# Modulation and projection weights of a two-block transformer kernel stored in HBM item by item

## The chip, the cores and the metric

The kernel runs on one core of one Trainium2 chip. The metric is the device time of one execution in microseconds (us), the median of several runs. Everything the kernel reads lies in the chip's HBM when it starts; how the host arranges the arrays there is outside the measured time.

## The reference

Two transformer blocks over one sequence of 512 tokens of width 1024, in float32. Cut to what the changed arrays feed:

```python
# first block
mod = silu(c) @ ada_w + ada_b                       # 1024 x 6144
shift1, scale1, gate1, shift2, scale2, gate2 = split(mod, 6)
h = rms_norm(x, norm1_g) * (1 + scale1) + shift1
z = h @ w_in                                        # 1024 x 3328
att = dilated_mixture_attention(q(z), k(z), v(z))
rw = rwkv7_bidirectional(token_shift(z[..., 3 * A:]), ...)
x = x + gate1 * (concatenate([att, rw]) @ w_out)    # 1024 x 1024
h2 = rms_norm(x, norm2_g) * (1 + scale2) + shift2
q = h2 @ w_query                                    # 1024 x 2048
...                                                 # 128 of 16384 one-neuron experts per token, gathered
x = x + gate2 * ff
# second block, with its own modulation from c_2 and ada_w2
x = x + gate_m * (hybrid_mixer(h @ w_in2) @ w_out2) # 1024 x 3856, 1024 x 1024
x = x + gate_f * hierarchical_moe(h)                # 32 experts
return rmsnorm(x, norm_final)
```

## The kernel before

All activations are held turned, `[128 partitions, 8, 512 tokens]`, the 1024 features as 8 blocks (`KD = 8`) of 128 partitions (`P`). A weight of 1024 rows is brought in by column slices, its "items": one item of 512 columns is 2 MB and lies in SBUF as `[128, 8, 512]`, so a partition holds 8 pieces of 512 floats, one of each block of 128 rows. In HBM the weight is stored as the reference has it, row by row; the 8 pieces of a partition lie 128 rows apart, and each is 512 floats, 2 KB, long.

Two helpers issue these loads. `Modulation.load` (L294) brings the 24 items of `ada_w` and `ada_w2` (12 each, L298) into 3 slots of `mod_w`; `on_vector` (L301) then multiplies each by the activated condition vector with ten VectorE instructions (L310, L313, L315), and `on_tensor` (L317) sums over partitions by four one-column matmuls (L320). `WeightRing.load` (L216) brings the 26 items of all projections (7 of `w_in`, 2 of `w_out`, 4 of `w_query`, 11 of `w_in2`, 2 of `w_out2`) into 3 slots of `weight_slots` (`RING = 3`, L222). Slot and order are fixed by hand: an item is issued when the item three before it is used up.

```python
src = self.core.dram["ada_w" if n < 12 else "ada_w2"][:, n % 12 * S:(n % 12 + 1) * S]
eng.dma_start(self.w[:, n % self.SLOTS, :, :], src.rearrange("(k p) n -> p k n", p=P))
```

The program is a row of stages, each a block of instruction streams for the five engines, with a barrier between blocks. The first ones are what the change bears on:

- `stage_load` (L257): SyncE's queue (SPq) issues `vec` (the vectors, the conditions among them) and the first three items of `mod_w`. ScalarE's queue (ACTq) issues `ident`, `ones` and `headones` (64 KB each); ScalarE waits for these three and for `vec`, and makes `cond` (L274). The block ends with that.
- `stage_front` (L388): SPq issues `x` (from `xT`, 2 MB, L410), item 3 of `mod_w` when item 0 is used, the first projection item, three more of `mod_w` and five more projection items. VectorE works off modulation items 0 to 3 (`NEEDED = 4`), which give the first shift and scale; beside it ScalarE squares `x` (L453), TensorE sums the squares (L423), and ScalarE makes the root (L455, L457). When both the scale (L329, L336) and the root are there, VectorE writes the normalised rows (L474), ScalarE adds the shift (L460), and TensorE multiplies (L438), 12 units of 8 matmuls, with one modulation item between units. From here on the loads of `mod_w` are issued from ACTq, one behind each evacuated unit.
- `stage_shifted` (L893): 14 more units (L923) with the last modulation items between them, then attention (L730 onwards), the RWKV scan, and `stage_project` for `w_out` and `w_query`, which splits weights and rows into upper and lower parts (L535, L588, L622) and multiplies in three terms (L662).
- From 797 to 2116 us the gathered experts: GpSimd gathers rows of 8 KB (the array `uv` has 2048 floats a row, L1736), VectorE and TensorE work them off. Then the second block: `stage_project` for `w_in2` and `w_out2`, the mixer, and the mixture of experts, whose weights already lie in HBM in pieces of 8 KB for each partition, as does `att_bias`.

`inputs_to_dram` arranges the arrays on the host, and `build` cuts the projection weights into items.

Of the kernel before, what the change touches and what calls it, by code (L numbers as in the profile page):

```python
# [25 lines left out]
P = 128  # L26
S = 512
TT = S // P
D = 1024
KD = D // P  # L30
# [33 lines left out]
RC = 64  # L64
RLEVELS = [2, 4, 8, 16, 32]
MIX_LEVELS = [1, 2, 4, 8, 16, 32]


def constant_tables():
# [36 lines left out]
    out["ret_total"] = paired(lambda g: np.broadcast_to(np.where(np.arange(S // RC) > 0, g ** float(RC), 0.0), (HD, S // RC)))  # L106
    out["mix_picks"] = np.stack([eye_small] + [small[m] for m in MIX_LEVELS], 1).astype(np.uint32)

# [90 lines left out]
RING = 3  # L199


class WeightRing:
# [7 lines left out]
        self.used = core.ctx.enter_context(core.nc.semaphore("weight_used"))  # L210

    def view(self, i):
        n = self.items[i].shape[1]
        return self.slots[:, i % RING, 0:KD * n].rearrange("p (k n) -> p k n", k=KD)

    def load(self, sp, upto):  # L216

        while self.issued < min(upto, len(self.items)):
            i = self.issued
            if i >= RING:  # L220
                sp.wait_ge(self.used, i - RING + 1)
            sp.dma_start(self.view(i), self.items[i].rearrange("(k p) n -> p k n", p=P)).then_inc(self.loaded[i % RING], 16)  # L222
            self.issued += 1

    def arrived(self, pe, i):
# [13 lines left out]
def allocate(core):  # L239

    nc = core.nc
    core.x = core.sb("x", [P, KD, S])
    core.vec = core.sb("vec", [P, NVEC])
    core.ident = core.sb("ident", [P, P])
    core.ones = core.sb("ones", [P, P])
    core.headones = core.sb("headones", [P, P])
    core.cond = core.sb("cond", [P, 2 * KD])
    core.mod = core.sb("mod", [P, 12 * KD])
    core.gain = core.sb("gain", [P, 4 * KD])
    core.root = core.sb("root", [P, S])  # L250

    core.h_rows = nc.dram_tensor("h_rows_kept", (S, D), F32, kind="Internal").ap()
    core.answered = nc.dram_tensor("answered", (2 * S, D), F32, kind="Internal").ap()
# [23 lines left out]
class Modulation:  # L277
# [14 lines left out]

    def load(self, eng, upto):
        for n in range(self.issued, min(upto, self.ITEMS)):  # L294
            src = self.core.dram["ada_w" if n < 12 else "ada_w2"][:, n % 12 * S:(n % 12 + 1) * S]
            if n >= self.SLOTS:
                eng.wait_ge(self.acc_ready, n - self.SLOTS + 1)
            eng.dma_start(self.w[:, n % self.SLOTS, :, :], src.rearrange("(k p) n -> p k n", p=P)).then_inc(self.loaded[n % self.SLOTS], 16)  # L298
            self.issued = n + 1

    def on_vector(self, dve, n):  # L301
# [75 lines left out]
def tiles_of(core, first, plan):  # L377

    found = []
    for i, (kind, evac) in enumerate(plan):  # L380
        n = core.ring.items[first + i].shape[1]
        if kind == "T":
            found.append((kind, [(f, min(P, n - f * P), S, evac[f]) for f in range(-(-n // P))]))
        else:
            found.append((kind, [(t, P, n, evac) for t in range(TT)]))
    return found
# [93 lines left out]
def stage_project(core, first, plan, rhs, only_dve=False, norm=None, root=None, router=None, start=None):  # L480

    nc, ring = core.nc, core.ring
    items = tiles_of(core, first, plan)
    CH = 4
    BANKS = 4
# [338 lines left out]
def inputs_to_dram(inputs):  # L826

    a = {k: np.asarray(v) for k, v in inputs.items()}
    cols = []
    for name, n in VEC_COLS:  # L830
        flat = a[name].reshape(-1)
        if name in ("q_norm_g", "k_norm_g"):
            flat = np.tile(flat, 2)
        cols.append(flat.reshape(n, P).T)
    rows = lambda name: a[name][0]
    dram = {"vec": np.concatenate(cols, 1), "xT": a["x"][0].T, "positions": a["positions_2"]}
    for name, src in (("ada_w", "ada_w"), ("ada_w2", "w_ada_2"), ("w_in", "w_in"), ("w_in2", "w_in_2"), ("w_out", "w_out"),
                      ("w_out2", "w_out_2"), ("w_query", "peer_w_query"), ("g_up", "g_up"), ("wa2", "gla_wa2_2")):
        dram[name] = rows(src)

    gate_up = np.concatenate([rows("expert_w_gate_2"), rows("expert_w_up_2")], 2)
    experts = np.concatenate([w.reshape(N_EXPERTS, -1, P, w.shape[2]).transpose(0, 2, 1, 3).reshape(N_EXPERTS * P, -1)
                              for w in (gate_up, rows("expert_w_down_2"))], 1)
    for u in range(MOE_UNITS):
        dram[f"experts{u}"] = experts[:, u * MOE_UNIT:(u + 1) * MOE_UNIT]
    dram["decay_up"] = np.concatenate(list(rows("w_decay_up")), 1)
    dram["a_up"] = np.concatenate(list(rows("a_gate_up")), 1)
    dram["keys"] = np.concatenate([rows("peer_sub_keys1").T, rows("peer_sub_keys2").T], 1)
    dram["uv"] = np.concatenate([rows("peer_u"), rows("peer_v")], 1)
    dram["router_w"] = np.concatenate([rows("router_group_w_2"), rows("router_expert_w_2")], 1)  # L850
    dram["router_b"] = np.concatenate([rows("router_group_b_2"), rows("router_expert_b_2")])[None]
    dram.update(constant_tables())
    return {k: np.ascontiguousarray(v) for k, v in dram.items()}


def build(nc, dram, out):
    with ExitStack() as ctx:
        core = Core(nc, dram, ctx)
        cuts = lambda w, widths: [w[:, sum(widths[:i]):sum(widths[:i + 1])] for i in range(len(widths))]
        IN1 = [512, 512, 512, 512, 512, 512, 256]  # L860
        IN2 = [384] * 8 + [256, 256, 272]
        core.ring = WeightRing(core, cuts(dram["w_in"], IN1) + cuts(dram["w_out"], [512] * 2)
                               + cuts(dram["w_query"], [512] * 4) + cuts(dram["w_in2"], IN2)
                               + cuts(dram["w_out2"], [512] * 2))
        allocate(core)
        mixed = core.sb("mixed", [P, KD, S])
        first_block(core, 0, mixed)
        second_block(core, 13, mixed, out)
        core.give_back()


def first_block(core, first, mixed):
    with ExitStack() as st:
        zr = core.sb("zr", [P, 14, S], ctx=st)
        with ExitStack() as s2:
            qk = core.sb("qk", [P, KD, S], ctx=s2)
            v = core.sb("v", [P, TT, S], ctx=s2)
            h = mixed
            with ExitStack() as s3:
                m = Modulation(core, s3)  # L880
                stage_load(core, m)
                stage_front(core, first, [("T", [copy_to(lambda f: qk[:, f, :])] * 4), ("T", [copy_to(lambda f: qk[:, 4 + f, :])] * 4),
                                                  ("N", copy_to(lambda t: v[:, t, :]))], h, m)
                stage_shifted(core, first + 3, h, zr, qk, m)
            stage_attention(core, qk, v, mixed)
        stage_rwkv(core, zr, mixed)
    stage_residual(core, first + 7, mixed, core.mod[:, 16:24])
    stage_peer(core, first + 9, mixed)
# [1237 lines left out]
def stage_mixer(core, zt, zg, v, mixed, lent):  # L2126
# [10 lines left out]
    nc, bank = core.nc, core.bank  # L2137
    NC, NL = S // RC, len(MIX_LEVELS)
    GATED, GLA, RET, UNITS = 3, 3, 4, 7
# [6 lines left out]
    with ExitStack() as st:  # L2146
# [67 lines left out]
        with nc.Block() as block:  # L2214
# [132 lines left out]
            def _(pool):  # L2347
                def first_halves(g, l):
                    m = MIX_LEVELS[l]
                    pool.wait_ge(summed, 2 * g + 1)  # L2350
                    if l >= 3:
                        pool.wait_ge(q_ready, NL * g + l - 2)
                        pool.wait_ge(k_ready, NL * g + l - 2)
                    elif g >= 1:
                        pool.wait_ge(q_ready, NL * (g - 1) + l + 4)
                        pool.wait_ge(k_ready, NL * (g - 1) + l + 4)
                    pool.tensor_tensor(columns(dec[l % 3], m, 0), middle(g, m), columns(cum[g % 2], m, 0), ALU.subtract).then_inc(lower, 1)

                def keys_at(g, l):
                    m = MIX_LEVELS[l]  # L2360
                    pool.wait_ge(dec_raised, NL * g + l + 1)
                    if NL * g + l >= 2:
                        before, at = divmod(NL * g + l - 2, NL)
                        pool.wait_ge(scored, score_no(before, at + 1, 1 if before == GLA else 0) + 1)
                    pool.tensor_tensor(columns(km[l % 2], m, 0), columns(k_of(g), m, 0), columns(dec[l % 3], m, 0), ALU.mult).then_inc(k_ready, 1)
# [37 lines left out]
            def _(dve):  # L2403
# [15 lines left out]
                def second_halves(g, l):  # L2419
                    m = MIX_LEVELS[l]  # L2420
                    if l >= 3:
# [7 lines left out]
                def queries_at(g, l):  # L2429
                    m = MIX_LEVELS[l]  # L2430
                    dve.wait_ge(dec_raised, NL * g + l + 1)
# [945 lines left out]
```

## Time and profile before

| | |
|---|---|
| median of 3 runs | 2894.83 us (2894.01 to 2900.89) |
| profiled execution, first to last instruction (span) | 2893.0 us |
| its own time outside the span | not recorded; the median of the runs is 1.8 us above the span |
| TensorE busy | 2394.9 us (83%) |
| VectorE busy | 1588.5 us (55%) |
| ScalarE, GpSimd busy | 1003.4 us (35%), 959.1 us (33%) |
| DMA | 770 MB in 174634 packets, mean 266 GB/s |

Busy time says how much work an engine had, not where the kernel waited. The page's line of 40 slices (72 us each) shows that stages differ: DMA is full in the first two slices and from about 800 to 2116 us, and nearly idle in between. A change to transfers is worth something only where an engine on the path waits for a transfer, so waits and the timeline of the first slice are the views to read.

### The profile page before, as it was taken

What the parts mean: (1) busy time and instruction counts of PE and PEld (TensorE: products, weight loads), DVE (VectorE), ACT (ScalarE), POOL (GpSimd) and SP (SyncE); (2) the same over time, 40 slices, a digit from 0 to 9 for tenths busy, and PEclk for the clock granted to TensorE, in tenths of its full rate; (3) what the DMA queues carried; (4) which work ended last, traced back from release to release, by engine and by line L of the source; (5) the groups of instructions that cost most, each with busy time, mean ns of one, the idle gap of its engine ahead of it and who ended that gap; (6) DMA issues with size and microseconds to landing.
All of it is one profiled execution on the core that took longest, in us unless ns stands there. A gap on an engine that the chain in (4) does not pass through costs nothing. (4 is left out here: it accounts for less than half of the span.)

```text
span 2893.0 us, 45416 instructions
## 1 busy us (share of the span) xinstructions
PE 2394.9 (83%) x17102; PEld 1380.4 (48%) x17102; DVE 1588.5 (55%) x3618; ACT 1003.4 (35%) x2571; POOL 959.1 (33%) x765
## 2 busy tenths in 40 slices
PE   6998979987998777777777777777779969889996
PEld 3544679975754222322233223232258758643333
DVE  6665465634566666767676666666543284420002
ACT  2122633333333333333333333332343342433433
POOL 0000021112146555555555555455520053123331
PEclk9999989998999999999999999999999966889998
DMA  9942100012079999999999999999942210369994
GB/s 374 372 170 76 55 13 4 5 56 96 31 296 420 420 420 418 417 413 417 413 416 415 413 413 415 415 413 411 416 176 87 95 40 2 122 243 361 378 356 174
DMA packets 174634, 770.12 MB, mean 266 GB/s; under 512 B 33728, under 2 KB 51792, under 8 KB 95056
## 3 DMA queue, kind: packets, MB, share of 16 engines
q0 software_dynamic: 87552, 545.34, 46.1%
q1 hardware_dynamic: 68176, 183.94, 17.1%
q10 hardware_dynamic: 18688, 37.95, 3.6%
q8 instruction: 135, 2.21, 0.3%
q14 instruction: 83, 0.68, 0.1%
HBM read 815.37 MB, written 16.78 MB: 288 GB/s over the span
## 5 line engine op out<-in xcount | busy, mean ns | idle before, releaser
L2086 PE MATMUL bank<-weight_slots,diagonals 128*128 128x512 f32 x1024 | 488.2, 620 | 158.6 <-ACT diagonals L2029 156.6
L1968 DVE SCALAR_TENSOR_TENSOR weight_slots<-weight_slots,h_rows 128x1024 f32<-128x1024 f32 x320 | 392.0, 1225 | 247.3 <-DMA weight_slots<-in_uv,expert_idx 245.7
L1736 POOL DMA_INDIRECT weight_slots<-in_uv,expert_idx x320 | 402.5, 1258 | 356.8 <-PE bank L2086 275.5
L2086 PE MATMUL bank<-expert_rows,first_scores 128*128 128x512 f32 x768 | 371.4, 621 | 144.8 <-ACT first_scores L2029 140.9
L2086 PEld LDWEIGHTS bank<-weight_slots,diagonals 128*128 128x128 f32 x1024 | 189.4, 195 | 449.0 <-ACT diagonals L2029 256.0
L1736 POOL DMA_INDIRECT expert_rows<-in_uv,expert_idx x192 | 282.7, 1473 | 314.0 <-PE bank L2086 182.5
L2018 ACT ACTIVATE expert_act<-expert_dot 128x2 f32<-128x2 f32 x256 | 52.0, 203 | 846.1 <-DVE weight_slots L1968 613.0
L1968 DVE SCALAR_TENSOR_TENSOR expert_rows<-expert_rows,h_rows 128x1024 f32<-128x1024 f32 x192 | 235.1, 1225 | 154.1 <-DMA expert_rows<-in_uv,expert_idx 151.0
L2086 PEld LDWEIGHTS bank<-expert_rows,first_scores 128*128 128x128 f32 x768 | 138.6, 193 | 369.4 <-ACT first_scores L2029 232.8
L588 DVE TENSOR_TENSOR w_lo<-weight_slots,w_hi 128x384 fp32r<-128x384 f32 (+3 forms) x152 | 99.1, 658 | 189.5 <-ACT w_hi L535 189.4
L662 PE MATMUL bank<-rhs_hi,w_lo 128*128 128x512 f32 (+1 forms) x440 | 175.6, 399 | 33.2 <-POOL rhs_lo L622 18.0
L662 PE MATMUL bank<-rhs_lo,w_hi 128*128 128x512 f32 (+1 forms) x440 | 174.7, 397 | 0.0
L662 PE MATMUL bank<-rhs_hi,w_hi 128*128 128x512 f32 (+1 forms) x440 | 174.5, 397 | 0.0
L535 ACT ACTIVATE w_hi<-weight_slots 128x384 fp32r<-128x384 f32 (+3 forms) x152 | 83.5, 553 | 210.0 <-PE bank L662 208.2
L3334 DVE TENSOR_TENSOR hidden<-hidden,bank 128x256 f32<-128x256 f32 x24 | 10.1, 421 | 242.2 <-ACT hidden L3191 242.2
L2023 ACT ACTIVATE expert_weight<-expert_act,expert_gate 128x1 f32<-128x1 f32 x512 | 122.9, 287 | 8.4
L2086 PE MATMUL bank<-weight_slots,first_scores 128*128 128x512 f32 x256 | 121.3, 596 | 0.0
L1028 POOL MEMSET lora<- 64x1024 f32 x1 | 0.9, 946 | 339.1 <-POOLq L710 339.1
L662 PEld LDWEIGHTS bank<-rhs_hi,w_lo 128*128 128x128 f32 (+1 forms) x440 | 84.2, 191 | 55.0 <-POOL rhs_lo L622 36.6
L3092 PE MATMUL bank<-expert_w,tokens_turned 128*64 128x512 f32 x448 | 104.2, 600 | 0.7 <-ACT tokens_turned L3185 0.7
L923 PE MATMUL bank<-mixed,weight_slots 128*128 128x512 f32 x224 | 102.3, 612 | 0.6 <-PEq L405 0.3
L313 DVE SCALAR_TENSOR_TENSOR mod_acc<-mod_w,cond,mod_acc 128x512 f32<-128x512 f32 x144 | 97.4, 745 | 0.0
(536 smaller groups left out, 4111.8 us busy)
## 6 DMA issues: line engine op xcount, KB each, us to landing
expert_w<-in_experts SPq DMA_DIRECT2D x55, 1024.0 KB, 12.1
expert_w_more<-in_experts SPq DMA_DIRECT2D x41, 1024.0 KB, 10.5
mod_w<-in_ada_w ACTq DMA_DIRECT2D x17, 2048.0 KB, 11.4
mod_w<-in_ada_w SPq DMA_DIRECT2D x7, 2048.0 KB, 16.1
weight_slots<-in_w_in SPq DMA_DIRECT2D x6, 2048.0 KB, 17.6
weight_slots<-in_w_in SPq DMA_DIRECT2D x8, 1536.0 KB, 6.5
att_bias<-in_att_bias SPq DMA_DIRECT2D x8, 1024.0 KB, 6.1
weight_slots<-in_w_out SPq DMA_DIRECT2D x4, 2048.0 KB, 8.7
```

Of the source, the lines that this page charges most:

```text
L313: dve.scalar_tensor_tensor(out=a, in0=w, scalar=c, in1=a, op0=ALU.mult, op1=ALU.add).then_inc(self.weighed, 1)
L535: act.activation(w_hi[:, c % CH, 0:w.shape[2]], w[:, k, :], ACT.Copy).then_inc(w_upper, 1)
L588: dve.tensor_tensor(w_lo[:, c % CH, 0:w.shape[2]], w[:, k, :], w_hi[:, c % CH, 0:w.shape[2]].bitcast(F32), ALU.subtract).then_inc(w_split, 1)
L662: mm = pe.matmul(out, a, b, start=k == 0 and j == 0, stop=k == KD - 1 and j == 2)
L923: mm = pe.matmul(core.bank[u % NB][:, :], w[:, k, (u % 4) * P:(u % 4) * P + P], h[:, k, :], start=k == 0, stop=k == KD - 1)
L1736: pool.indirect_dma_start(self.rows[n % self.SLOTS], None, self.core.dram["uv"], bass.IndirectOffsetOnAxis(self.idx[:, t, column:column + ...
L1968: dve.scalar_tensor_tensor(out=u, in0=u, scalar=1.0, in1=hN[:, t, :], op0=ALU.mult, op1=ALU.mult, accum_out=dot[:, j:j + 1]).then_inc(dott ...
L2018: act.activation(act_out[:, j:j + PAIR], dot[:, j:j + PAIR], ACT.Gelu).then_inc(gelued, 1)
L2023: act.activation(weight[:, j + i:j + i + 1], act_out[:, j + i:j + i + 1], ACT.Identity, scale=gates[:, t, column + i:column + i + 1]).then ...
L2086: mm = pe.matmul(bank[2 * (t % 2) + half][:, :], diag[j], rows[j][:, D + half * S:D + half * S + S], start=column == 0, stop=column == HK - 1)
L3092: mm = pe.matmul(gate_up_bank[n % 2][mine(half), :], tok[:, n % 2, k, mine(half)], both[half][:, k % HALF * S:k % HALF * S + S], start=k = ...
L3334: dve.tensor_tensor(hid[:, :], hid[:, :], gate_up_bank[n % 2][:, D_EXPERT:], ALU.mult).then_inc(r.hidden_ready, 1)
```

## The change

The host stores every item as one array `[128, 8 * columns]`, with a partition's 8 pieces side by side. A load's source and destination are then one run per partition: 16 KB for an item of 512 columns, 12 KB for 384, 8 to 8.5 KB for 256 and 272. Each projection item becomes an HBM array of its own (26 in place of 5), the modulation weights become two arrays `[12, 128, 4096]`. Bytes, slots, instructions, their order and every wait stay the same; `xT` keeps its pieces of 2 KB.

```diff
+RING_ITEMS = [("w_in", [512] * 6 + [256]), ("w_out", [512] * 2), ("w_query", [512] * 4), ("w_in2", [384] * 8 + [256, 256, 272]), ("w_out2", [512] * 2)]
+def in_partitions(w):
+    return w.reshape(KD, P, w.shape[1]).transpose(1, 0, 2).reshape(P, KD * w.shape[1])
...
-        n = self.items[i].shape[1]
+        n = self.items[i].shape[1] // KD
...
-            sp.dma_start(self.view(i), self.items[i].rearrange("(k p) n -> p k n", p=P)).then_inc(self.loaded[i % RING], 16)
+            sp.dma_start(self.view(i), self.items[i].rearrange("p (k n) -> p k n", k=KD)).then_inc(self.loaded[i % RING], 16)
...
-            src = self.core.dram["ada_w" if n < 12 else "ada_w2"][:, n % 12 * S:(n % 12 + 1) * S]
+            src = self.core.dram["ada_w" if n < 12 else "ada_w2"][n % 12, :, :]
...
-            eng.dma_start(self.w[:, n % self.SLOTS, :, :], src.rearrange("(k p) n -> p k n", p=P)).then_inc(self.loaded[n % self.SLOTS], 16)
+            eng.dma_start(self.w[:, n % self.SLOTS, :, :], src.rearrange("p (k n) -> p k n", k=KD)).then_inc(self.loaded[n % self.SLOTS], 16)
...
+    for name, src in (("ada_w", "ada_w"), ("ada_w2", "w_ada_2")):
+        dram[name] = np.stack([in_partitions(w) for w in np.split(rows(src), 12, 1)])
+    source = {"w_in": "w_in", "w_in2": "w_in_2", "w_out": "w_out", "w_out2": "w_out_2", "w_query": "peer_w_query"}
+    for name, widths in RING_ITEMS:
+        for i, n in enumerate(widths):
+            dram[f"{name}_{i}"] = in_partitions(rows(source[name])[:, sum(widths[:i]):sum(widths[:i]) + n])
```

SPq's instructions at the start of the program before (a name says destination<-source, then partitions and the free dimensions of the transfer; "x3" is three in a row):

```order
L265 DMA vec<-in_vec 128x230
L298 DMA mod_w<-in_ada_w 128x8x512 x3
L261 UNCONDITIONAL_BRANCH
L406 UNCONDITIONAL_BRANCH
L162 ISA
L410 DMA x<-in_xT 128x8x512
L298 DMA mod_w<-in_ada_w 128x8x512
L222 DMA weight_slots<-in_w_in 128x8x512
L298 DMA mod_w<-in_ada_w 128x8x512 x3
L222 DMA weight_slots<-in_w_in 128x8x512 x5
```

The same place now:

```order
L273 DMA vec<-in_vec 128x230
L306 DMA mod_w<-in_ada_w 128x4096 x3
L269 UNCONDITIONAL_BRANCH
L414 UNCONDITIONAL_BRANCH
L170 ISA
L418 DMA x<-in_xT 128x8x512
L306 DMA mod_w<-in_ada_w 128x4096
L230 DMA weight_slots<-in_w_in 128x4096
L306 DMA mod_w<-in_ada_w 128x4096 x3
L230 DMA weight_slots<-in_w_in 128x4096 x5
```

No instruction changes its place; the 50 weight loads go from eight pieces for each partition to one run.

## Rows read from the trace of the kernel before

**Rows 1.** Waits of the whole span that a DMA ended: total us, times, longest us
```profile
DVE weight_slots L1968 <- DMA weight_slots<-in_uv,expert_idx: 245.7, 307, 1.8
...
DVE mod_acc L310 <- DMA mod_w<-in_ada_w: 28.4, 5, 9.5
ACT mixed L453 <- DMA x<-in_xT: 17.7, 1, 17.7
...
ACT cond L274 <- DMA headones<-in_headones: 4.3, 1, 4.3
```

**Rows 2.** Line 662, projection matmuls of the later stages: what their idle time waited for
```profile
its engine sat idle before it (us, times) until:
  POOL rhs_lo L622: 54.5, 6
  DVE w_lo L588: 15.2, 2
```

**Rows 3.** Timeline of the first 42 us: start, us, engine, line [idle before <-releaser]
```profile
1.20 4.78 SPq L298 DMA_DIRECT2D mod_w<-in_ada_w  x3
...
7.86 0.21 ACT L274 ACTIVATE cond<-vec 128x16 f32<-128x16 f32 x1 [4.28 <-DMA headones<-in_headones]
8.39 2.90 SPq L410 DMA_DIRECT2D x<-in_xT  x1
9.55 0.88 DVE L310 TENSOR_SCALAR mod_acc<-mod_w,cond 128x512 f32<-128x512 f32 x2 [9.55 <-DMA mod_w<-in_ada_w]
...
15.05 0.87 DVE L310 TENSOR_SCALAR mod_acc<-mod_w,cond 128x512 f32<-128x512 f32 x2
...
25.42 0.69 DVE L315 TENSOR_TENSOR mod_acc<-mod_acc 128x512 f32<-128x512 f32 x1
25.79 4.27 ACT L453 ACTIVATE mixed<-x 128x512 f32<-128x512 f32 x8 [17.72 <-DMA x<-in_xT]
...
31.23 0.88 DVE L310 TENSOR_SCALAR mod_acc<-mod_w,cond 128x512 f32<-128x512 f32 x2 [5.12 <-DMA mod_w<-in_ada_w]
...
36.12 0.69 DVE L315 TENSOR_TENSOR mod_acc<-mod_acc 128x512 f32<-128x512 f32 x1
...
38.17 0.17 DVE L336 SCALAR_TENSOR_TENSOR gain<-mod,vec 128x8 f32<-128x8 f32 x1
...
38.92 0.63 ACT L457 ACTIVATE root<-root 128x512 f32<-128x512 f32 x1
39.67 5.39 DVE L474 SCALAR_TENSOR_TENSOR mixed<-x,gain,root 128x512 f32<-128x512 f32 x8 [1.33 <-ACT root L457]
...
41.32 22.54 PE L438 MATMUL bank<-mixed,weight_slots 128*128 128x512 f32 x48 [3.40 <-ACT mixed L460]
```

**Rows 4.** Windows: stretch, busy us by engine, granted clock, DMA share, GB/s (last column)
```profile
core 0: us, PE busy (x) PEld busy (x) DVE busy (x) ACT busy (x) POOL busy (x), PEclk, DMA share, GB/s
...
9.50:41.30 31.80, 15.49 (x48) 10.00 (x49) 23.99 (x41) 8.91 (x14) 0.00 (x0) 1.00 1.05 387
41.30:100.00 58.70, 58.53 (x162) 28.18 (x163) 44.65 (x74) 8.69 (x14) 0.00 (x0) 0.97 1.05 387
100.00:135.00 35.00, 34.70 (x108) 17.08 (x106) 25.31 (x41) 2.88 (x5) 0.00 (x0) 1.00 1.01 370
...
1000.00:1200.00 200.00, 150.18 (x323) 59.10 (x321) 138.24 (x359) 66.46 (x219) 103.83 (x80) 0.97 1.01 420
1200.00:1400.00 200.00, 150.22 (x335) 60.00 (x336) 137.54 (x350) 66.32 (x214) 107.12 (x80) 0.99 1.01 413
```

**Rows 5.** The timeline of TensorE: one unit and the next one's start
```profile
111.84 7.11 PE L438 MATMUL bank<-weight_slots,mixed 128*128 128x512 f32 x16
118.79 0.95 PE L320 MATMUL bank<-ones,mod_acc 128*128 128x1 f32 x8
119.60 7.11 PE L438 MATMUL bank<-weight_slots,mixed 128*128 128x512 f32 x16
```

**Rows 6.** DMA issues: count, KB each, median us from issue to landing
```profile
att_bias<-in_att_bias SPq DMA_DIRECT2D x8, 1024.0 KB, 6.1
...
ident<-in_ident ACTq DMA_DIRECT2D x1, 64.0 KB, 2.3
ones<-in_ones ACTq DMA_DIRECT2D x1, 64.0 KB, 4.9
headones<-in_headones ACTq DMA_DIRECT2D x1, 64.0 KB, 6.2
```

More of the change, by code:

```diff
@@ L380, in tiles_of @@
     for i, (kind, evac) in enumerate(plan):
-        n = core.ring.items[first + i].shape[1]
+        n = core.ring.items[first + i].shape[1] // KD
         if kind == "T":
@@ L836, in inputs_to_dram @@
     dram = {"vec": np.concatenate(cols, 1), "xT": a["x"][0].T, "positions": a["positions_2"]}
-    for name, src in (("ada_w", "ada_w"), ("ada_w2", "w_ada_2"), ("w_in", "w_in"), ("w_in2", "w_in_2"), ("w_out", "w_out"),
-                      ("w_out2", "w_out_2"), ("w_query", "peer_w_query"), ("g_up", "g_up"), ("wa2", "gla_wa2_2")):
+    for name, src in (("g_up", "g_up"), ("wa2", "gla_wa2_2")):
         dram[name] = rows(src)
+    for name, src in (("ada_w", "ada_w"), ("ada_w2", "w_ada_2")):
[4 more added lines that the diff above has]
+            dram[f"{name}_{i}"] = in_partitions(rows(source[name])[:, sum(widths[:i]):sum(widths[:i]) + n])
     gate_up = np.concatenate([rows("expert_w_gate_2"), rows("expert_w_up_2")], 2)
@@ L858, in build @@
         core = Core(nc, dram, ctx)
[L859 to L864, printed above, removed]
+        core.ring = WeightRing(core, [dram[f"{name}_{i}"] for name, widths in RING_ITEMS for i in range(len(widths))])
         allocate(core)
```

## The prediction, made before the change was run

> **What bounds the kernel now.** The change touches nothing but how weight transfers are cut, so I read first the waits that a DMA ended, over the whole span [rows 1]. The large one, 245.7 us, is VectorE waiting for gathered expert rows; these are other arrays, and they stay as they are. Of the changed transfers only `mod_w` appears, 28.4 us in 5 waits. `weight_slots` loaded by SyncE appears nowhere: the projections of the later stages sat idle for GpSimd (54.5 us) and VectorE (15.2 us) and never for a weight [rows 2].
>
> So I read the timeline of the first 42 us [rows 3]. VectorE starts at 9.55 when item 0 of `mod_w` lands, needs 5.5 us for an item (9.55 to 15.05), finishes three by 26.11 (25.42 + 0.69), and then waits 5.12 us for item 3, which lands at 31.23. Its fourth sum ends at 36.81 (36.12 + 0.69), and the scale stands 1.53 us later, at 38.34. Beside it runs a second chain: `x` lands at 25.79, is squared, summed and rooted, and the root stands at 39.55 (38.92 + 0.63). The later of the two, the root, by 1.2 us, starts the normalised rows at 39.67, and TensorE starts the first projection at 41.32.
>
> From there on TensorE is the bound: busy 58.53 of 58.70 us up to 100 and 34.70 of 35.00 up to 135 [rows 4]. The DMA engines are full beside it, at 387 GB/s, but nothing on the path waits: two of the five waits for `mod_w` (9.55 and 5.12) are on the starting path, and the other 13.7 us are VectorE's, inside a stretch in which TensorE has no gap to speak of.
>
> **What a long piece is worth.** With pieces of 2 KB the DMA engines moved 387 GB/s when full. With the gathers' pieces of 8 KB they moved 420 and 413, at no higher share [rows 4]; take 416. `x` and item 3, which lie one behind the other in SPq's queue, landed 5.44 us apart [rows 3], and 2.097 MB at 387 GB/s is 5.42 us. No row has a piece of 16 KB in a data queue, so I estimate it from those two. Spread over 16 engines, 387 GB/s is 84.7 ns for a 2 KB piece and 416 GB/s 315 ns for 8 KB: 38.4 ns a KB and 8 ns a piece, so 16 KB takes about 622 ns, which is 421 GB/s and 4.98 us for 2 MB. The gain is 0.44 us an item. Its ends: nothing (the gathers owe their rate to something else), or 0.55 us, the whole of the 8 ns saved on all 64 pieces an engine. I take 0.44, which the two rates give.
>
> The Trainium skill, "DMA: Bandwidth & Descriptors", Specifications, puts the smallest transfer for full rate at 512 bytes; by that the old pieces of 2 KB were long enough, the gain would be 0, and the sum 2894.8. The trace speaks against it, by 387 against 413 to 420 GB/s [rows 4].
>
> **The change part by part.**
>
> *The first items of `mod_w`.* `x` lies behind items 0 to 2 in the queue and is itself unchanged: it lands 3 x 0.44 = 1.3 us sooner, at 24.5. Squares, sums and root follow at unchanged durations, so the root stands at 38.2. Item 3 is the fourth changed transfer and lands 4 x 0.44 = 1.8 us sooner, at 29.4, after VectorE is free (26.11 - 0.44 = 25.7); the scale stands at 36.5. The root stays the later chain, now by 1.7 us. Saved: **1.3 us**, with 0 and 3 x 0.55 = 1.65 as its ends.
>
> *The other 20 items of `mod_w`.* They lie beside TensorE. A unit takes 7.76 us (111.84 to 119.60) [rows 5] and needs one modulation item and a quarter of a projection item: 1.25 x 5.42 = 6.8 us of full DMA, now 6.2. The cover was there and grows by 0.55 us; VectorE's 13.7 us of waits shrink, and the path gains 0. If that cover were gone, each unit would cost the excess over 7.76 us.
>
> *The 26 projection items.* The first lies behind item 3, so it landed about 31.23 + 5.42 = 36.7 and now about 29.4 + 5.0 = 34.4; TensorE wants it at about 40. The later ones are hidden, since no wait names them [rows 2]: 0.
>
> *Issuing.* Three loads of `mod_w` hold SPq for 4.78 us [rows 3]; with an eighth of the pieces this should shrink. Nobody waits behind SPq there: `x` is issued at 8.39, when ScalarE's `cond` has ended the block. 0 either way. ACTq's loads stand behind evacuations in a ScalarE that idles. Host arrangement costs no device time.
>
> The sum: 2893.0 - 1.3 = 2891.7 us of span. The median of the runs is 1.8 us above that profiled span, so the time is **2893.5 us**. That is 0.05% better; a measurement of this kernel tells about 0.3%, 8.7 us, from no change.
>
> A ceiling: if the weights came for nothing, VectorE would still need 4 x 5.5 us behind `cond`, and the scale would stand at 8.1 + 0.5 + 22 + 1.5 = 32.1, so the path can shorten by 7.5 us at the very most. No mechanism of the transfers reaches 8.7.
>
> **The rivals.**
>
> *Small loads stuck behind long pieces.* `ident`, `ones` and `headones` have 64 KB each, 8 pieces of 512 bytes an engine, on ACTq. `ident`, ahead of the weights, landed in 2.3 us; `ones` and `headones`, beside `mod_w`, in 4.9 and 6.2 [rows 6], and `headones` held `cond` to 7.86 [rows 3]. If the DMA engines take turns between the queues by the piece, each of these 16 small pieces now waits for one of 622 ns: they land no sooner than 3.0 + 16 x 0.62 = 12.9, and at worst when all three items are through, about 2.5 + 3 x 4.98 = 17.5. VectorE then starts 0.6 us later and has 22 us to do, so the scale stands 24.1 us after that landing: 37.0 to 41.6. It decides when the landing is later than 38.2 - 24.1 = 14.1; at worst the start moves by 41.6 - 39.55 = +2.1 us instead of -1.3: **2896.9**. For it: the 6.2 us. Against: the old delay may lie in making the descriptors, which get fewer. The Trainium skill, "DMA: Bandwidth & Descriptors", Queues, rings and completion order, says that an engine goes round its queues and changes only after a packet; the landing times agree, but no run here shows how long a packet is with these pieces.
>
> *No gain.* Either a run of 16 KB is cut again into short pieces, or the gathers were faster for another reason. Against the cut: `att_bias`, 8 KB in one run, moved 1 MB in 6.1 us [rows 6]. Time: **2894.8**.
>
> *Slower: the partitions' runs collide in HBM.* Before, neighbouring partitions read 24 KB apart in `ada_w` (6144 floats) and 13 KB apart in `w_in`; now they read exactly 16 KB apart, and engines that run in step would ask for addresses that are powers of two apart. If this slowed a transfer, the path would turn to DMA once an item takes over 7.76 / 1.25 = 6.2 us (338 GB/s). At half the rate, 10.8 us an item: three transfers ahead of `x` and item 3 behind it cost 4 x 5.4 = 21.6 us, and twelve units each 1.25 x 10.8 - 7.76 = 5.7, 69 us: about **2985**. Against it: `att_bias`, 8 KB apart, shows nothing of the kind. The Trainium skill, "DMA: Bandwidth & Descriptors", Latency and other measured facts, reports that copies with a pitch of 512 KiB and more between partitions lost rate and calls its cause inferred; 16 KB is below its list, and no run here shows it.
>
> **How the numbers follow.** Forecast (1.3 us gained, the root still last) 0.45; small loads stuck 0.30; no gain 0.20; collision 0.05. The first three lie between 2893.2 and 2896.9, all within 0.3%. The runs scatter from 0.8 below to 6.1 above their median, which I put around these: 2889 to 2901 leaves out the collision and about a tenth of the rest. Faster by over 0.3% needs 8.7 us, more than the ceiling, and is left to scatter: 0.04. Slower: the collision and scatter, 0.07. Within 0.3%: 0.89.
>
> **What would show it.** Right: the windows of 9.5 to 41.3 read above 410 GB/s except while `x` (still 2 KB) moves; ScalarE's squares start near 24.5, item 3 is taken up near 29.4, TensorE's L438 starts near 40.0, and every later stage keeps its length. The small loads are right or wrong by `cond`: near 7.9 the forecast holds, past 14 the rival does, and then VectorE, not the root, ends last. No gain shows as 387 GB/s again, the collision as less. The forecast is wrong if any later stage, gathers included, changes its length, for then something other than these transfers has moved.

## The result and the profile after

The changed kernel takes 2901.29 us (median of 11 runs, 2899.82 to 2907.54); the kernel before, in runs of the same sessions, 2895.88 us (11 runs, 2892.25 to 2901.90). The ratio is 1.0022 with a 95% interval of 1.0014 to 1.0030: slower by 4 to 9 us, inside the 0.3% that the prediction called no change, but on the other side of the forecast of 2893.5, and 0.3 us outside its range of 2889 to 2901. The profiled execution has a span of 2898.7 us, 5.7 more than before.

The loss arises in the first 46 us: the normalised rows start 6.13 us later than before, the first gather 5.5 us later (802.5 against 797.0), and the end lies 5.7 us later. The timeline of the changed kernel (columns as in [rows 3]; lines are 8 higher than before):

```profile
1.20 1.36 SPq L306 DMA_DIRECT2D mod_w<-in_ada_w  x3
...
15.58 0.21 ACT L282 ACTIVATE cond<-vec 128x16 f32<-128x16 f32 x1 [12.14 <-DMA headones<-in_headones]
16.09 0.88 DVE L318 TENSOR_SCALAR mod_acc<-mod_w,cond 128x512 f32<-128x512 f32 x2 [16.09 <-PEq L269]
16.11 0.38 SPq L418 DMA_DIRECT2D x<-in_xT  x1
...
27.15 4.27 ACT L461 ACTIVATE mixed<-x 128x512 f32<-128x512 f32 x8 [11.36 <-DMA x<-in_xT]
...
31.96 0.69 DVE L323 TENSOR_TENSOR mod_acc<-mod_acc 128x512 f32<-128x512 f32 x1
...
32.71 1.87 PE L328 MATMUL bank<-ones,mod_acc 128*128 128x1 f32 x8 [3.62 <-DVE mod_acc L323]
...
34.44 8.67 PE L431 MATMUL bank<-mixed,ones 128*128 128x512 f32 x16
...
44.14 0.17 DVE L344 SCALAR_TENSOR_TENSOR gain<-mod,vec 128x8 f32<-128x8 f32 x1
45.05 0.63 ACT L465 ACTIVATE root<-root 128x512 f32<-128x512 f32 x1
45.80 5.39 DVE L482 SCALAR_TENSOR_TENSOR mixed<-x,gain,root 128x512 f32<-128x512 f32 x8 [1.49 <-ACT root L465]
```

`cond` starts at 15.58 instead of 7.86, held by `headones`; VectorE, which used to wait for item 0 of `mod_w`, now waits for the barrier behind `cond` and starts at 16.09 instead of 9.55. That is 6.5 us, and the normalised rows start 6.13 us later, 45.80 against 39.67 [rows 3]. `x`, too, is issued only behind that barrier, at 16.11 instead of 8.39, and lands at 27.15 instead of 25.79. The DMA issues of the changed kernel (count, KB each, us to landing) point to the cause, beside [rows 6]: the two tables issued beside `mod_w` take 9.3 and 13.9 us instead of 4.9 and 6.2, and `ident`, which goes ahead of it, takes 2.3 as before.

```profile
ident<-in_ident ACTq DMA_DIRECT2D x1, 64.0 KB, 2.3
ones<-in_ones ACTq DMA_DIRECT2D x1, 64.0 KB, 9.3
headones<-in_headones ACTq DMA_DIRECT2D x1, 64.0 KB, 13.9
```

The waits of the whole span that a DMA ended no longer contain `mod_w` at all; the 28.4 us of [rows 1] are gone. Of the other two waits of the start, 4.3 and 17.7 us in [rows 1], one has grown and one has shrunk:

```profile
ACT cond L282 <- DMA headones<-in_headones: 12.1, 1, 12.1
ACT mixed L461 <- DMA x<-in_xT: 11.4, 1, 11.4
```

The transfers themselves did become faster: 430 GB/s where nothing but long pieces fills the DMA engines (the window is shown with the experiment on `vec`), against 387. Windows of the changed kernel (last columns: granted clock, DMA share, GB/s) show the engines no longer full beside TensorE, 0.93 and 0.81 against 1.05 and 1.01 in [rows 4]; about half of that is that they moved 33 MB there instead of 36.

```profile
41.30:100.00 58.70, 54.99 (x155) 26.48 (x154) 44.17 (x73) 11.45 (x17) 0.00 (x0) 0.97 0.93 374
100.00:135.00 35.00, 34.85 (x112) 17.79 (x111) 23.58 (x40) 2.99 (x5) 0.00 (x0) 1.00 0.81 316
1000.00:1200.00 200.00, 151.93 (x323) 59.93 (x321) 138.84 (x359) 66.01 (x218) 103.13 (x79) 0.97 1.01 419
```

The last row is the gathers, unchanged (420 GB/s before). So the long pieces gave slack where there was slack already, and took 6 us where small transfers were waited for.

### The profile page after: what moved, and what is told of

It reads as the page before. It is cut to its first block and busy times, and to the rows that moved or that the text cites. A ratio compares the mean times of both kernels' runs of the same rounds, so it can differ in the third digit from the quotient of the medians.

```text
span 2898.7 us, 45416 instructions
## 1 busy us (share of the span) xinstructions
PE 2389.1 (82%) x17102; PEld 1378.7 (48%) x17102; DVE 1588.0 (55%) x3618; ACT 1003.3 (35%) x2571; POOL 957.8 (33%) x765
## 6 DMA issues: line engine op xcount, KB each, us to landing
mod_w<-in_ada_w SPq DMA_DIRECT2D x7, 2048.0 KB, 13.4
```

## The experiments

The theory after the result: a DMA engine takes turns between the two queues by the piece, so each small piece of `ones` and `headones` waits for a 16 KB piece of `mod_w`; the later `cond` starts VectorE late; and TensorE, which must finish the product with item 2 before it may sum the squares, carries that to the root. Rivals: long pieces arrive late by themselves, or the new layout costs elsewhere; and, for the last link, that the landing of `x` sets the root, as the prediction had it.

A time below is the median of the runs, beside the median of the kernel before in runs of the same session. The ratio with its 95% interval is an estimate from all of these runs; it is not the quotient of the two medians and differs from it by up to 0.0009. A microsecond or two can't be told from nothing by it, so the place of an effect is read from the timelines.

### The three tables ahead of the weights, long pieces

```diff
 sp.dma_start(core.vec[:, :], core.dram["vec"])
+sp.dma_start(core.ident[:, :], ...)       # the same for ones, headones
 m.load(sp, m.SLOTS)
...
-act.dma_start(core.ident[:, :], ...)      # the same for ones, headones
```

> The changed kernel, with ident, ones and headones issued from SyncE's queue ahead of the first modulation items instead of from ScalarE's queue beside them. Theory (small loads take turns, piece by piece, with 16 KB pieces): the turns are gone, cond starts near 4.5 us instead of 15.58, VectorE takes item 0 near 9.4, the normalised rows (VectorE's 128x512 multiply by gain and root) start near 39.5 instead of 45.80, and the time is within 2 us of the kernel before, that is some 5 to 6 us under the changed kernel. If x sets the root, as the prediction had it, the rows start about 1 us before the old kernel's 39.67; if item 2 sets it, through TensorE's order, about 0.2 us before. Rival (the long pieces themselves are slow to arrive, or the array layout costs elsewhere): cond comes early, but item 0 lands late or a later stage is longer, and the time stays 5 to 6 us over the kernel before.

Measured: 2898.31 us against 2896.81, ratio 1.0005 (0.9996 to 1.0014). Its timeline:

```profile
2.61 1.38 SPq L306 DMA_DIRECT2D mod_w<-in_ada_w  x3
4.16 0.22 ACT L282 ACTIVATE cond<-vec 128x16 f32<-128x16 f32 x1 [2.13 <-DMA headones<-in_headones]
...
11.34 0.88 DVE L318 TENSOR_SCALAR mod_acc<-mod_w,cond 128x512 f32<-128x512 f32 x2 [11.34 <-DMA mod_w<-in_ada_w]
...
40.99 5.39 DVE L482 SCALAR_TENSOR_TENSOR mixed<-x,gain,root 128x512 f32<-128x512 f32 x8 [1.50 <-ACT root L465]
```

`cond` is early, as expected, and 4.8 of the 6.1 us are back. Item 0 was expected at 9.4 and landed at 11.34, so the rows stay 1.3 us behind the kernel before: the weights are issued at 2.61 instead of 1.20, behind the tables. The time is that of the kernel before within the interval.

### The same order with the old pieces of 2 KB

The same edit to the kernel before.

> The kernel before (2 KB pieces) with the same reordering of the three small loads. Theory: cond, at 7.86 before, was not on the path (item 0 landed at 9.55), so cond comes near 4.5, the rows start within 0.4 us of 39.67, and the time is that of the kernel before within 0.1%. Rival (the order is worth something by itself, so that the first experiment proves nothing about long pieces): it gains 1 us or more at the start of the rows.

Measured: 2897.91 us against 2896.81, ratio 1.0010 (1.0000 to 1.0020).

```profile
10.79 0.88 DVE L310 TENSOR_SCALAR mod_acc<-mod_w,cond 128x512 f32<-128x512 f32 x2 [10.79 <-DMA mod_w<-in_ada_w]
...
40.55 5.39 DVE L474 SCALAR_TENSOR_TENSOR mixed<-x,gain,root 128x512 f32<-128x512 f32 x8 [0.98 <-ACT root L457]
```

The order gains nothing by itself; it costs 0.9 us at the rows, more than the 0.4 expected, since the weights start later. Against this kernel the long pieces bring item 0 another 0.55 us later (11.34), though the bytes ahead of it are the same. The trace also holds a record of every piece that a DMA engine moved, with its queue, start and length (no view lists them). By these, the median of the 16 engines is through with item 0 sooner with the long pieces, at 9.58 against 9.87, but the last one later, at 10.96 against 10.28, and the item counts as landed with the last. Why one or two engines lag is open.

### Long pieces for the projections alone

```diff
-src = self.core.dram[...][n % 12, :, :]               # modulation stored as before
+src = self.core.dram[...][:, n % 12 * S:(n % 12 + 1) * S]
```

> Only the projection items stored item by item; the modulation weights as before, in 2 KB pieces. Theory (all of the loss is in the first three modulation items): cond near 7.9, rows near 39.7, time that of the kernel before within 0.1%. From 50 us on the modulation items, issued from ScalarE's queue in 2 KB pieces, take turns with 16 KB pieces of projection items on SyncE's queue, so they land much later than the 11.4 us they took, but TensorE has slack for them. Rival (long projection items cost something too): the time is 2 us or more over the kernel before, lost after 41 us.

Measured: 2896.94 us against 2896.81, ratio 1.0000 (0.9991 to 1.0010).

```profile
8.62 0.22 ACT L282 ACTIVATE cond<-vec 128x16 f32<-128x16 f32 x1 [5.04 <-DMA headones<-in_headones]
...
39.74 5.39 DVE L482 SCALAR_TENSOR_TENSOR mixed<-x,gain,root 128x512 f32<-128x512 f32 x8 [1.25 <-ACT root L465]
```

The rows are back where they were, and no cost or gain of the 26 projection items shows, within an interval of some 3 us either way. The loss is with the modulation items.

### Modulation items in two pieces of 8 KB

```diff
-src = self.core.dram[...][n % 12, :, :]
+src = self.core.dram[...][n % 12, :, :, 0:KD * S // PIECES]   # PIECES = 2; rows of 2048 + 16 floats in HBM
```

> The changed kernel with each partition's share of a modulation item in two pieces of 8 KB, 64 bytes apart, instead of one of 16 KB. Theory (one small piece per long piece): the 16 small pieces an engine of ones and headones wait half as long each, 16 x 0.34 instead of 16 x 0.64 us, so cond comes 4.8 us sooner than 15.58 less what the slow first pieces cost, between 9 and 11 us, and the rows start between 39.5 and 41.5. Rival (descriptors are what holds the small loads, fewer are better): cond lies between 15.6 and 7.9 only by chance; were it the number of bytes ahead rather than the length of a piece, cond would stay at 15 to 16.

Measured: 2897.46 us against 2896.81, ratio 0.9997 (0.9988 to 1.0006). Missed on both sides: `cond` starts half a microsecond below the expected span, and the rows just above theirs.

```profile
8.50 0.22 ACT L283 ACTIVATE cond<-vec 128x16 f32<-128x16 f32 x1 [5.06 <-DMA headones<-in_headones]
...
10.67 0.88 DVE L319 TENSOR_SCALAR mod_acc<-mod_w,cond 128x512 f32<-128x512 f32 x2 [10.67 <-DMA mod_w<-in_ada_w]
...
41.61 5.39 DVE L483 SCALAR_TENSOR_TENSOR mixed<-x,gain,root 128x512 f32<-128x512 f32 x8 [1.49 <-ACT root L466]
```

Its DMA issues say why `cond` was too early:

```profile
ones<-in_ones ACTq DMA_DIRECT2D x1, 64.0 KB, 2.3
headones<-in_headones ACTq DMA_DIRECT2D x1, 64.0 KB, 6.8
```

`ones` was through as the first long piece began to move, so only one of the two tables was held, and the landings do not measure the turn. `cond` no longer holds VectorE; it waits for item 0 again. 4.2 of the 6.1 us at the rows are back, and 1.9 stay.

### One of the tables moved

`headones` alone is issued from SyncE's queue ahead of the weights; `ones` stays.

> The changed kernel with headones alone moved ahead of the modulation items on SyncE's queue; ones stays on ScalarE's, beside them. Theory (each small piece waits for one 16 KB piece): half the 16 small pieces an engine are gone from the turns, 8 x 0.64 = 5.1 us, and the modulation items are issued 0.45 us later: cond between 10.5 and 11, rows near 40.8. If the turns do not count pieces, cond stays at 15.6 or falls to where moving all three put it, 4.2.

Measured: one run, 2895.14 us. Missed:

```profile
3.64 0.22 ACT L282 ACTIVATE cond<-vec 128x16 f32<-128x16 f32 x1 [0.68 <-DMA headones<-in_headones]
...
40.49 5.39 DVE L482 SCALAR_TENSOR_TENSOR mixed<-x,gain,root 128x512 f32<-128x512 f32 x8 [1.49 <-ACT root L465]
```

`cond` came at 3.64, not 10.5: the weights were issued at 1.67 instead of 1.20, and that was enough for `ones` to land in 2.1 us. Half a microsecond decides whether a small load is ahead of the long pieces or among them.

### More and fewer small pieces

With the issue times left alone, the number of small pieces was changed: `headones` in twice as many pieces of half the size, or `ones` and `headones` as one array, one piece of 1 KB for each partition.

```diff
# more: rows of 64 + 16 floats in HBM
-act.dma_start(core.headones[:, :], ...)
+act.dma_start(core.headones[:, :].rearrange("p (a c) -> p a c", a=2), core.dram["headones"][:, :, 0:P // 2])
# fewer: ones and headones in one array
-act.dma_start(core.ones[:, :], ...)
-act.dma_start(core.headones[:, :], ...)
+act.dma_start(core.tables[:, :], ...)
```

> The changed kernel with headones in twice as many pieces of half the size (256 bytes; 16 instead of 8 an engine); bytes, queue and order unchanged. Theory (each small piece waits for one 16 KB piece, whatever its size): 24 instead of 16 small pieces take turns, 8 x 0.64 = 5.1 us more, cond near 20.7 instead of 15.58, just as the last of the three items' 24 long pieces an engine go through; the rows start 29.7 us after VectorE's start, near 50.9. Rival (the bytes of the queues share the engines): cond stays within 0.5 us of 15.6.

> The changed kernel with ones and headones as one array, one piece of 1 KB for each partition: 8 instead of 16 small pieces an engine, same bytes, same queue, issued where ones was. Theory: 5.1 us less, cond near 10.5, VectorE starts near 11, the rows near 40.8, and the time is 4 to 6 us under the changed kernel, within 0.1% of the kernel before. Rival (bytes, or the number of transfers): cond stays within 0.5 us of 15.6, or within 0.5 of the place where a transfer alone would put it.

Measured with more pieces: one run, 2905.31 us. `cond` and the rows in its timeline, and its DMA issues:

```profile
19.76 0.22 ACT L282 ACTIVATE cond<-vec 128x16 f32<-128x16 f32 x1 [16.15 <-DMA headones<-in_headones]
...
50.27 5.39 DVE L482 SCALAR_TENSOR_TENSOR mixed<-x,gain,root 128x512 f32<-128x512 f32 x8 [1.49 <-ACT root L465]
```

```profile
ones<-in_ones ACTq DMA_DIRECT2D x1, 64.0 KB, 8.7
headones<-in_headones ACTq DMA_DIRECT2D x1, 64.0 KB, 18.1
```

With fewer: 2897.47 us against 2897.15, ratio 1.0000 (0.9990 to 1.0010).

```profile
11.39 0.22 ACT L281 ACTIVATE cond<-vec 128x16 f32<-128x16 f32 x1 [8.44 <-DMA tables<-in_tables]
...
42.72 5.39 DVE L481 SCALAR_TENSOR_TENSOR mixed<-x,gain,root 128x512 f32<-128x512 f32 x8 [1.49 <-ACT root L464]
```

With the same bytes in the same queue, 24, 16 and 8 small pieces of the two tables an engine give `cond` at 19.76, 15.58 and 11.39. The bytes don't count, the pieces do. The step is 4.2 us for 8 pieces, less than the 5.1 expected, because a load has landed only when the last of the 16 DMA engines is through with it, and the last lags behind by 2.4, 1.7 and 1.0 us with 8, 16 and 24 pieces. The median engine is through at 8.6, 13.4 and 18.3, which is 4.8 and 4.9 us a step, or 0.61 a piece. Within one kernel the turn can be read more closely: in the changed kernel `ones` lands at 1.18 + 9.3 = 10.5 and `headones`, 8 pieces an engine later, at 1.67 + 13.9 = 15.6: 0.64 us a piece. With 16 pieces it is 1.68 + 18.1 = 19.8 against 1.19 + 8.7 = 9.9: 0.62. A 16 KB piece at the 430 GB/s measured below takes 16 x 16384 / 430000 = 0.61 us. The records of the pieces show the turn itself: a run of 16 KB is one record of 611 ns, and between 5 and 13 us of the changed kernel 201 small pieces and 202 long ones start. With the 8 KB pieces of the experiment above (309 ns each) it is 78 and 80 between 5 and 6.7 us. One small piece waits for one long one.

### `cond` waits for `vec` alone

Transfers and their order as in the changed kernel; TensorE waits for the tables ahead of its first use.

```diff
-act.wait_ge(in_loaded, 64)
+act.wait_ge(in_loaded, 16)                  # the tables count on tables_loaded
...
+pe.wait_ge(core.tables_loaded, 48)
 for n in range(m.NEEDED - 1):
     m.on_tensor(pe, n)
```

> The changed kernel, its transfers and their order as they are; only cond no longer waits for ident, ones and headones: it waits for vec, and TensorE waits for the three tables before its first use of ones. Theory (the wait for headones behind long pieces is what delays VectorE): cond near 3.5 us, VectorE takes item 0 when it lands, near 10.2 (the last of its bytes share turns with the small loads), the rows start 29.7 us later as in the changed kernel (16.09 to 45.80), near 39.9, and the time is that of the kernel before within 0.1%, 5 to 6 us under the changed kernel. The small loads still land near 15, just ahead of TensorE's first use at 15.7. Rival (long pieces slow VectorE's start for another reason): the rows stay beyond 43.

Measured: 2897.91 us against 2896.83, ratio 0.9995 (0.9986 to 1.0004). Its timeline, and then a window of it in which only long pieces move:

```profile
3.45 0.22 ACT L283 ACTIVATE cond<-vec 128x16 f32<-128x16 f32 x1
...
9.73 0.88 DVE L319 TENSOR_SCALAR mod_acc<-mod_w,cond 128x512 f32<-128x512 f32 x2 [9.73 <-DMA mod_w<-in_ada_w]
...
25.18 4.27 ACT L463 ACTIVATE mixed<-x 128x512 f32<-128x512 f32 x8 [21.51 <-DMA x<-in_xT]
...
28.08 9.77 PE L433 MATMUL bank<-mixed,ones 128*128 128x512 f32 x16
...
40.54 5.39 DVE L484 SCALAR_TENSOR_TENSOR mixed<-x,gain,root 128x512 f32<-128x512 f32 x8 [1.49 <-ACT root L467]
```

```profile
27.00:41.00 14.00, 11.63 (x30) 6.06 (x30) 6.35 (x12) 6.25 (x9) 0.00 (x0) 0.97 1.01 430
```

The tables still land late (13.3 us for `headones`), and taking their wait away from `cond` brings 5.3 of the 6.1 us at the rows back: the wait was the cost. The rest bears on the last link: `x` landed at 25.18, 0.6 us sooner than before, and yet the sums started 0.2 us later, at 28.08 against 27.89, and the rows 0.9 us later, the other 0.7 of it by longer sums (9.77 against 9.09). An earlier `x` did not bring an earlier root.

### The sums ahead of the product with item 2

```diff
-for n in range(m.NEEDED - 1):
+for n in range(m.NEEDED - 2):
     m.on_tensor(pe, n)
...                                          # the sums of squares
+m.on_tensor(pe, m.NEEDED - 2)
 m.on_tensor(pe, m.NEEDED - 1)
```

Added to the kernel above:

> As the one before, and TensorE's sums of squares are put ahead of its product with item 2 instead of behind it. Theory (TensorE's order, not the landing of x, sets the root): x lands near 25.5, the sums start near 26 instead of behind item 2, the root stands near 37.3, item 3 lands near 30.4 and the scale stands near 37.5, so the rows start near 37.6, 2 us before the kernel before; the time is 2 to 3 us under it, at the edge of what five rounds tell. Rival (x sets the root, as the prediction had it): the rows move by less than 0.3 us against the experiment before.

Measured: 2896.05 us against 2896.83, ratio 0.9994 (0.9985 to 1.0003).

```profile
26.44 9.27 PE L433 MATMUL bank<-mixed,ones 128*128 128x512 f32 x16 [3.58 <-ACT mixed L464]
...
38.39 5.39 DVE L485 SCALAR_TENSOR_TENSOR mixed<-x,gain,root 128x512 f32<-128x512 f32 x8 [0.60 <-ACT root L468]
```

The rows start at 38.39, 2.15 us ahead of the experiment before with the same transfers, and 1.3 us ahead of the kernel before. TensorE's order set the root. The time is at most that much better; the interval holds 1.

The same edit to the kernel before, alone:

> The kernel before (2 KB pieces), with the sums ahead of the product with item 2 and nothing else. Theory: the sums start near 26.4 instead of 27.89, paced by ScalarE's squares, the root stands near 38.0 instead of 39.55, and the rows start near 38.5, where the scale (38.34) takes over: 1.2 us sooner. Rival (x sets the root): the rows stay at 39.67.

Measured: 2896.97 us against 2896.83, ratio 0.9997 (0.9988 to 1.0007).

```profile
26.35 10.16 PE L423 MATMUL bank<-mixed,ones 128*128 128x512 f32 x16 [3.93 <-ACT mixed L454]
...
39.20 5.39 DVE L475 SCALAR_TENSOR_TENSOR mixed<-x,gain,root 128x512 f32<-128x512 f32 x8 [0.60 <-ACT root L458]
```

The sums start 1.5 us sooner, as expected, but take 10.16 us instead of 9.09, and the rows gain 0.5 us, not 1.2. The order was a limit there too; what was freed is mostly given back. The trace shows where: TensorE's weight loads for the sums follow each other at 0.85 us until near 32.5 us and at 0.43 us from then on; in the kernel before the pace doubled near 32, after 4 us of sums instead of 6.

## Why the prediction was wrong

**The rate** was right in kind and a little small: 430 GB/s where 421 was estimated, against 387 before [rows 4]. (The upper end of the gain, 0.55 us an item, does not follow from its own terms: 64 pieces at 8 ns are 0.51.) **The cover** was right: VectorE's waits for `mod_w` are gone and the path gained nothing by it, and the projection items alone changed nothing that can be told (ratio 1.0000, 0.9991 to 1.0010). That the time stayed within 0.3% of the kernel before, which the prediction gave 0.89, is no credit to its path: the loss happened to be smaller than that.

**The step that failed first** was the choice between the forecast and the rival of the small loads, 0.45 against 0.30. The rival came true: its landing, put between 12.9 and 17.5, was 15.6. [rows 6] had a hint, three equal loads in 2.3, 4.9 and 6.2 us, the slow two beside `mod_w`, but no proof: turns with pieces of 85 ns would explain 16 x 0.085 = 1.4 of the 3.9 us that `headones` took longer than `ident`, and what the rest was no run separates. The prediction set against the rival that descriptors would be made sooner; SyncE did issue its three loads in 1.36 us instead of 4.78, and it did not help the tables.

**The step that failed in size** is the price in that rival: "the scale stands 24.1 us after that landing", with the root left where `x` puts it, so at worst +2.1 us. Measured +6.1 at a landing in the middle of the range, where the rival's own terms give 15.6 + 24.1 = 39.7 for the scale, which is where the rows started before. The second chain in the prediction ran from the landing of `x` through squares and sums to the root. It left out that TensorE works in order, and that the products with items 0 to 2 stand ahead of the sums. The timeline of the kernel before had it, in two rows that the prediction did not read:

```profile
26.17 1.86 PE L320 MATMUL bank<-ones,mod_acc 128*128 128x1 f32 x8 [3.62 <-DVE mod_acc L315]
...
27.89 9.09 PE L423 MATMUL bank<-mixed,ones 128*128 128x512 f32 x16
```

The product with item 2 starts when VectorE's third sum is there, and the sums start as it ends, though ScalarE had made the first square 0.5 us (4.27 / 8) after `x` landed at 25.79. So the root hung on VectorE's third sum, and what delays VectorE's start delays the root by as much: from 16.09, 16.6 us to the third sum (32.65), 1.8 to the start of the sums (34.44), 8.7 of sums, 2.7 to the rows; before, from 9.55, it was 16.6, 1.8, 9.1 and 2.7. The same order held the scale, which was put 1.53 us behind VectorE's fourth sum. In the changed kernel that sum ended at 38.14, and the product with it stood behind the sums of squares:

```profile
37.45 0.69 DVE L323 TENSOR_TENSOR mod_acc<-mod_acc 128x512 f32<-128x512 f32 x1
...
42.94 0.95 PE L328 MATMUL bank<-ones,mod_acc 128*128 128x1 f32 x8
```

The scale stood at 44.31, 28.7 us after the landing of `headones` and not 24.1, and the root at 45.68; the rival's sign that VectorE would end last did not come. The prediction also left `x` where it was in this rival, though it had read that `x` is issued when `cond` has ended the block: `x` landed 1.36 us later than before, hidden behind the product with item 2.

The 1.3 us forecast for `x` landing sooner could not be had for the same reason. With `cond` out of the way `x` did land sooner, and the rows did not start sooner until the sums were moved ahead.

**The collision in HBM** did not happen: 430 GB/s with partitions 16 KB apart. Nor was a run cut again into short pieces, the other side of the rival of no gain: one record holds all 16 KB. The Trainium skill, "DMA: Bandwidth & Descriptors", Queues, rings and completion order, says that an engine goes round its queues and changes only after a packet. The runs agree, with a run of 16 KB as one turn: 0.62 to 0.64 us by the landings, and one long record for each small one.

## What to carry to other kernels

Here a longer piece raised the rate of its own queue, and the waiting time of each small transfer in another queue by one long piece for each small one. Before pieces are lengthened, list the small loads in flight beside them and who waits for them; keep them ahead (which cost 0.9 us at the rows here, since the weights started later), make them few pieces, or let only their first user wait. And when a chain of several engines is priced, read each engine's order too: an instruction can stand behind work that it does not depend on.

## What the hardware showed beyond that

Profiled executions differ in TensorE's granted clock in a stage far from the change. In some the stretch from 640 to 750 us ran at 0.81 instead of 0.86 of full speed, that is with more time at the lower of its two levels, 1.2 instead of 2.4 GHz, though TensorE was busy for 31.5 of the 40 us ahead of it in both. This is the window of the kernel before, and then that of the kernel before with only the sums moved:

```profile
640.00:750.00 110.00, 85.21 (x306) 60.12 (x305) 51.64 (x65) 50.85 (x81) 38.57 (x28) 0.86 0.29 101
```

```profile
640.00:750.00 110.00, 85.34 (x289) 58.51 (x288) 49.49 (x63) 49.34 (x79) 37.37 (x28) 0.81 0.28 100
```

Both have the old layout, and the moved sums lie 600 us ahead of this stretch; whether one and the same kernel differs so here, two profiles of two kernels don't show. The second, 0.5 us ahead at the rows, starts its first gather at 800.8 instead of 797.0. So the span of a single profile (2897.0 for the second) says less than its timeline does; a shift of a few microseconds has to be read at its place, or from many runs: those of the kernel before lie between 2890.8 and 2903.8.
